# First stage's norm scale applied behind its products, in a two-layer encoder

## What was changed

Stage 0 transposes x itself. The norm gains of stage 0 are loaded as eight rows of 128, transposed to columns (`gain_cols`), and multiplied in, eight blocks apart, where the transposed x is copied out of PSUM. The norm's scale is applied behind the products: in the first pair as a per-partition scalar of the tanh and of the hidden product (half the scale, half its square); in pairs 1 to 10 by a multiplication of the summed gate and up tiles with a row of scales (`scale_row`), which TensorE spreads to all partitions from a diagonal. The first unit is issued in twelve parts, with the transposes of tile 1 between them. Ten products of a tile of ones stand at TensorE's start and eight before the first unit, where two of the identity stood. The gains and the identity are issued from ScalarE's queue, and the halves of the first gate unit stand each behind its tile of x.

```diff
...
-        ones = hid[0:1, 0, 0:P]
-        FIRST_GAIN = bank(UP, 2), bank(UP, 3)
+
+
+        ones, gain_rows = att[:, 2, :], att[0:KT, 3, :]
+        diagonal, scale_row = att[:, 0:2, :], lg[:, 0, :]
+        half_scale, half_square = nw[:, 0, 0:NT], nw[:, 1, 0:NT]
+        GAIN_TURNED, SCALE_ROW = bank(Y, 3, 0, KT), bank(Y, 1, 0, S)
         lru_conv = xs[:, 0, 0:512].rearrange("p (t s) -> p t s", t=2)
...
             def load_pre(s):
-                if s:
-                    sp.wait_ge(xs_ready, quarter(s - 1, 1, 1) + 1)
+                if s > 1:
+                    sp.wait_ge(xs_ready, xs_number(s - 1, 1, 1) + 1)
                 l, part = divmod(s, 3)
...
-            sp.dma_start(gains[0:1, 0, :], a["ffn1_norm_pre"][0:1, :]).then_inc(gain_loaded, 16)
-            load_x(0)
-            sp.dma_start(ident[:, :], consts["ident"][:, :]).then_inc(ident_loaded, 16)
-            for h in range(2):
+            def load_first(h):
                 sp.dma_start(cols(0, raw)[:, 4 * h:4 * h + 4, :],
                              a["ffn1_w_gate"][0, HALF * h:HALF * h + HALF, 0:UC].rearrange("(k p) n -> p k n", p=P)).then_inc(raw_loaded[0] if h else first_loaded, 16)
+
+            load_x(0)
+            load_first(0)
             load_x(1)
+            load_first(1)
             load_cols(1, a["ffn1_w_up"], 0, 0)
...
                 for _ in range(n):
-                    nc.tensor.matmul(bank(Y, 1, 0, P), ident[:, :], ident[:, :], start=True, stop=True)
+                    nc.tensor.matmul(bank(Y, 1, 0, P), ones, ones, start=True, stop=True)
...
-                pe.wait_ge(xs_ready, quarter(s, t, h) + 1)
+                src = xs if s else x
+                if s:
+                    pe.wait_ge(xs_ready, xs_number(s, t, h) + 1)
+                else:
+                    pe.wait_ge(x_loaded[t][h], 16)
                 for kt in range(4 * h, 4 * h + 4):
                     tr = nc.tensor.transpose(UP[:, 1024 * t + P * kt:1024 * t + P * kt + P],
-                                             xs[:, t, kt * P:(kt + 1) * P], ident[:, :])
+                                             src[:, t, kt * P:(kt + 1) * P], ident[:, :])
                 tr.then_inc(xs_turned, 1)
...
-            def first_unit(t):
+            def first_unit(t, half, product):
                 dst, tok = bank(Y, 2 * t, 0, UC), slice(t * P, t * P + P)
-                h, o = cols(0, whi), cols(0, wlo)
-                for half in range(2):
-                    part = range(4 * half, 4 * half + 4)
+                w, level = ((whi, 0), (wlo, 0), (whi, 1))[product]
+                if product == 0:
                     pe.wait_ge(hi_ready if half else first_hi, 1)
                     pe.wait_ge(xT_hi, quarter(0, t, half) + 1)
-                    for kt in part:
-                        nc.tensor.matmul(dst, xT[:, kt, 0, tok], h[:, kt, :], start=kt == 0, stop=False)
+                elif product == 1:
                     pe.wait_ge(lo_ready if half else first_lo, 1)
-                    for kt in part:
-                        nc.tensor.matmul(dst, xT[:, kt, 0, tok], o[:, kt, :], start=False, stop=False)
+                else:
                     pe.wait_ge(xT_lo, quarter(0, t, half) + 1)
-                    for kt in part:
-                        mm = nc.tensor.matmul(dst, xT[:, kt, 1, tok], h[:, kt, :], start=False, stop=kt == KT - 1)
-                mm.then_inc(unit_used if t else tok_first, 1)
+                first, last = half == product == 0, half == 1 and product == (2 if t else 1)
+                for kt in range(4 * half, 4 * half + 4):
+                    mm = nc.tensor.matmul(dst, xT[:, kt, level, tok], cols(0, w)[:, kt, :], start=first and kt == 0, stop=last and kt == KT - 1)
+                if last:
+                    mm.then_inc(unit_used if t else tok_first, 1)
...
             def enter_first():
-                pe.wait_ge(gain_loaded, 16)
                 pe.wait_ge(ones_set, 1)
-                for h in range(2):
-                    nc.tensor.matmul(FIRST_GAIN[h], ones, gains[0:1, 0, feature_half(h)], start=True, stop=True).then_inc(gain_spread, 1)
+                keep_clock(10)
+                pe.wait_ge(gain_loaded, 16)
                 pe.wait_ge(ident_loaded, 16)
-                keep_clock(2)
+                nc.tensor.transpose(GAIN_TURNED, gain_rows, ident[0:KT, 0:KT]).then_inc(gain_turned, 1)
                 turn(0, 0, 0)
                 turn(0, 0, 1)
-                first_unit(0)
-                pe.wait_ge(consts_loaded, 32)
-                nc.tensor.matmul(UP[0:8, 0:SHIFTS], table[:, :], onehot[:, :], start=True, stop=True).then_inc(vec_done, 1)
+                keep_clock(8)
+                first_unit(0, 0, 0)
+                first_unit(0, 0, 2)
                 turn(0, 1, 0)
                 turn(0, 1, 1)
-                first_unit(1)
+                first_unit(0, 0, 1)
+                first_unit(1, 0, 0)
+                first_unit(1, 0, 1)
+                first_unit(0, 1, 0)
+                first_unit(0, 1, 2)
+                first_unit(1, 0, 2)
+                first_unit(1, 1, 0)
+                first_unit(0, 1, 1)
+                first_unit(1, 1, 1)
+                first_unit(1, 1, 2)
+                pe.wait_ge(consts_loaded, 32)
+                nc.tensor.matmul(UP[0:8, 0:SHIFTS], table[:, :], onehot[:, :], start=True, stop=True).then_inc(vec_done, 1)
                 second_unit(0)
                 second_unit(1)
+                for t in range(NT):
+                    pe.wait_ge(scale_ready, t + 1)
+                    mm = nc.tensor.matmul(SCALE_ROW[:, t * P:t * P + P], ones, diagonal[:, t, :], start=True, stop=True)
+                mm.then_inc(scale_spread, 1)
...
                 act.wait_ge(xs_turned, quarter(s, t, h) + 1)
+                if s == 0:
+                    act.wait_ge(gain_ready, 1)
+                    for kt in range(4 * h, 4 * h + 4):
+                        ins = A.activation(xT[:, kt, 0, t * P:t * P + P], UP[:, 1024 * t + P * kt:1024 * t + P * kt + P], ACT.Copy,
+                                           scale=gain_cols[:, kt:kt + 1])
+                    ins.then_inc(xT_hi, 1)
+                    return
                 A.activation(xT[:, 4 * h:4 * h + 4, 0, t * P:t * P + P],
...
             def enter_first():
-                for t in range(NT):
-                    for h in range(2):
-                        square_x(0, t, h)
-                    norm_root(0, t, PRE)
-                    if t == 0:
-                        split_first(0)
-                        turned_hi(0, 0, 0)
-                        turned_hi(0, 0, 1)
-                        split_first(1)
+                square_x(0, 0, 0)
+                turned_hi(0, 0, 0)
+                turned_hi(0, 0, 1)
+                split_first(0)
+                square_x(0, 0, 1)
+                norm_root(0, 0, PRE)
+                turned_hi(0, 1, 0)
+                split_first(1)
+                turned_hi(0, 1, 1)
                 split(1)
                 for h in range(2):
-                    turned_hi(0, 1, h)
+                    square_x(0, 1, h)
+                norm_root(0, 1, PRE)
...
                         act.wait_ge(unit_used, ffn_unit(s, "up", 0) + 1)
-                    A.activation(tanh[:, t, :], bank(Y, 2 * t, 0, UC), ACT.Tanh, scale=0.5).then_inc(tok_tanh, 1)
+                    if s == 0:
+                        act.wait_ge(scale_ready, t + 1)
+                    A.activation(tanh[:, t, :], bank(Y, 2 * t, 0, UC), ACT.Tanh, scale=half_scale[:, t:t + 1] if s == 0 else 0.5).then_inc(tok_tanh, 1)
...
                     lead()
-                    act.wait_ge(gate_sum, pair_number(s, i) + 1)
+                    act.wait_ge(gate_sum if s else gate_scaled, pair_number(s, i) + 1)
                     if i == 1:
...
+            act.dma_start(gain_rows, a["ffn1_norm_pre"][0:1, :].rearrange("a (k p) -> (a k) p", p=P)).then_inc(gain_loaded, 16)
+            act.dma_start(ident[:, :], consts["ident"][:, :]).then_inc(ident_loaded, 16)
             load_root_table()
...
             def weigh_x(s, t, h):
-                if s:
-                    dve.wait_ge(pre_loaded, 16 * s)
-                    dve.wait_ge(x_half, quarter(s - 1, t, h) + 1)
-                    gain = gains[:, 0, feature_half(h)]
-                else:
-                    dve.wait_ge(gain_spread, h + 1)
-                    gain = FIRST_GAIN[h]
+                dve.wait_ge(pre_loaded, 16 * s)
+                dve.wait_ge(x_half, quarter(s - 1, t, h) + 1)
                 V.scalar_tensor_tensor(xs[:, t, feature_half(h)], x[:, t, feature_half(h)], rs[:, t, PRE:PRE + 1],
-                                       gain, ALU.mult, ALU.mult).then_inc(xs_ready, 1)
+                                       gains[:, 0, feature_half(h)], ALU.mult, ALU.mult).then_inc(xs_ready, 1)
...
                 tok = slice(t * P, t * P + P)
+                if s == 0:
+                    for kt in range(4 * h, 4 * h + 4):
```

(93 more changed lines are left out.)

## The computation

```python
def rms_norm(x, g):
    xf = x.astype(jnp.float32)
    y = xf * lax.rsqrt(jnp.mean(xf * xf, axis=-1, keepdims=True) + EPS)
    return (y * g.astype(jnp.float32)).astype(x.dtype)

def swiglu(h, w_gate, w_up, w_down):
    return (jax.nn.silu(h @ w_gate) * (h @ w_up)) @ w_down

for l in range(DEPTH):
    h = rms_norm(x, ffn1_norm_pre[l])
    h = swiglu(h, ffn1_w_gate[l], ffn1_w_up[l], ffn1_w_down[l])
    x = x + 0.5 * rms_norm(h, ffn1_norm_post[l])
    ...
```

## The kernel as it stood

| what | value |
|---|---|
| time, median of 3 runs | 961.98 us (961.67 to 962.05) |
| the profiled execution's own time | 960.49 us, span 958.7 us |
| TensorE busy | 946.5 us, 99% |
| VectorE busy | 655.7 us, 68% |
| ScalarE busy | 525.2 us, 55% |
| chain that ended last | PE 86%, DVE 7%, ACT 3%, DMA 2%, issue 1% |

### Its profile

The page is one execution under the profiler, slowest core; times in us unless marked ns, Lnnn a source line. Parts: engine busy times, 40 slices in busy tenths (PEclk is TensorE's granted clock), DMA queues, the critical chain, the costliest instruction groups (busy, mean ns, idle before and its releaser), DMA issues.

```text
span 958.7 us, 13061 instructions
## 1 busy us (share of the span) xinstructions
PE 946.5 (99%) x5322; PEld 822.2 (86%) x5322; DVE 655.7 (68%) x927; ACT 525.2 (55%) x691; POOL 25.2 (3%) x44
## 2 busy tenths in 40 slices
PE   8999999999999999999999999999999999999997
PEld 6888888879987888888888888888899888888886
DVE  6865856686788865656687676657768887665664
ACT  6545445557775644544556444445687665544542
POOL 0310000000000003000000000000000000000000
PEclk9999999999999999999999999999999999999999
DMA  9688555446524767565466656655553266565541
GB/s 300 197 262 285 191 178 196 153 160 235 174 91 132 243 222 216 179 203 189 137 209 215 229 176 189 204 178 188 187 196 132 96 209 202 181 204 186 182 169 45
DMA packets 131613, 180.30 MB, mean 188 GB/s; under 512 B 4081, under 2 KB 114809, under 8 KB 131554
## 3 DMA queue, kind: packets, MB, share of 16 engines
q1 hardware_dynamic: 129362, 175.72, 56.0%
q0 software_dynamic: 2192, 3.76, 1.8%
HBM read 178.40 MB, written 2.63 MB: 189 GB/s over the span
## 4 chain that ended last, share of the span: by engine, by line
PE 86%; DVE 7%; ACT 3%; DMA 2%; issue 1%; SPq 0%; DVEq 0%
PE UP L418 30%; PE Y L445 23%; PE UP L423 16%; PE UP L705 7%; PE Y L433 2%; DMA raw<-in_ffn_w_up 2%; DVE wlo L1092 1%; PE Y L473 1%; ACT junk L811 1%; PE Y L475 1%; PE Y L479 1%; PE UP L453 1%; DVE xs L1156 1%; DMA raw<-in_w_in 1%; DVE x L1161 1%
## 5 line engine op out<-in xcount | busy, mean ns | idle before, releaser
L1092 DVE TENSOR_TENSOR wlo<-raw,whi 128x2048 fp32r<-128x2048 f32 x152 | 348.0, 2291 | 148.7 <-ACT whi L794 148.6
L794 ACT ACTIVATE whi<-raw 128x2048 fp32r<-128x2048 f32 x159 | 304.1, 1913 | 106.4 <-DMA raw<-in_ffn_w_gate 79.8
L418 PE MATMUL UP<-xT,whi 128*128 128x512 f32 x1280 | 304.7, 390 | 0.0
L418 PEld LDWEIGHTS UP<-xT,whi 128*128 128x128 f32 x1280 | 237.4, 188 | 47.5
L445 PE MATMUL Y<-whi,yT 128*128 128x512 f32 x736 | 206.5, 391 | 0.0
L423 PEld LDWEIGHTS UP<-xT,wlo 128*128 128x128 f32 x1280 | 164.1, 191 | 6.2
L423 PE MATMUL UP<-xT,wlo 128*128 128x256 f32 x1280 | 166.0, 283 | 0.0
L445 PEld LDWEIGHTS Y<-whi,yT 128*128 128x128 f32 x736 | 135.1, 188 | 25.7
L445 PE MATMUL Y<-wlo,yT 128*128 128x512 f32 x368 | 113.6, 390 | 0.0
L886 ACT ACTIVATE gate_small<-UP 128x512 f32<-128x512 f32 x40 | 23.8, 595 | 112.3 <-PE UP L423 112.3
L705 PE MATMUL UP<-xT,whi 128*128 128x256 f32 x448 | 82.2, 285 | 0.0
(11 more groups left out here) (200 smaller groups left out, 776.2 us busy)
## 6 DMA issues: line engine op xcount, KB each, us to landing
raw<-in_ffn_w_up SPq DMA_DIRECT2D x44, 1024.0 KB, 5.3
raw<-in_ffn_w_down SPq DMA_DIRECT2D x44, 1024.0 KB, 5.0
raw<-in_ffn_w_gate SPq DMA_DIRECT2D x43, 1024.0 KB, 5.4
raw<-in_w_in SPq DMA_DIRECT2D x20, 1024.0 KB, 5.6
raw<-in_w_out SPq DMA_DIRECT2D x8, 1024.0 KB, 5.0
gains<-in_ffn_norm_post SPq DMA_DIRECT2D x4, 512.0 KB, 5.8
shift_scratch<-shift_rows POOLq DMA_DIRECT2D x1, 1536.0 KB, 13.1
gains<-in_ffn_norm_pre SPq DMA_DIRECT2D x3, 512.0 KB, 6.5
```

The source lines that it names most:

```text
L418: nc.tensor.matmul(bank(UP, b + c), h[:, kt, c * P:c * P + P], xT[:, kt, :, :].rearrange("p h s -> p (h s)"), start=kt == 0, stop=False, s ...
L794: A.activation(whi[:, k % RING, :], raw[:, k % RING, :], ACT.Copy).then_inc(hi_ready, 1)
L1092: V.tensor_tensor(wlo[:, k % RING, :], raw[:, k % RING, :], whi[:, k % RING, :].bitcast(F32), ALU.subtract).then_inc(lo_ready, 1)
```

## Forecast, written ahead of the run

The first 26 us were taken as bound by a chain of loads, splits and products; starting the first feature unit 1.4 to 2.7 us sooner, with nothing lost later, gave 959.9 us, range 958.7 to 961.3.

## On the chip

About level: a run takes 0.23% less time than it did.

The kernel after takes 958.06 us, median of 22 runs (957.5 to 959.13). The kernel before, run beside it, has a median of 960.55 us over 22 runs (958.79 to 962.75); its first three runs, 961.67 to 962.05, lie in the upper part of that spread. Without these three the mean of before is 960.31 us, and the mean of after is 958.05. The ratio of the runs taken side by side is 0.9977, 95% interval 0.9971 to 0.9983: 0.23% faster, about 2.2 us. The profiled execution of the kernel after took 957.9 us, with a span of 956.1 us.

The account below looks back on a forecast made before the run.

Parts of the forecast that it names:

- A gain of 1.4 to 2.7 us at the first feature unit: End of the entry: the first feature unit was to start at 23.0 to 24.3 us, where it was 25.70.
- The 20 instructions of ones: TensorE's start: ones products run from about 1 us, end at 6 to 7 us, and later work runs at the fast rate.
- The first product: TensorE at the entry: starts at about 10 us, hardly other than 9.71, as the first weight split stands behind two narrow-operation groups.
- the up split: ScalarE at the entry: reaches its split of the up weights at 14.3 to 15.7 us.
- the low part: ScalarE's low part of the split up weights: put at 18.5 to 19.9 us.
- the second unit: Unit ahead of the first feature unit: done at 22.5 to 23.8 us, then 0.5 us for spreading the scale.
- 0.65 us of idle time of TensorE: Before tile 1's transposes: goes, with 0.55 us behind them, since tile 1 no longer waits for its norm.
- VectorE's 1.4 us more in each pair: Ten pairs of the first stage: added work lies off the path, as VectorE idles 9.68 us at a time there.
- The load order: Entry loads: the up load is issued 0.8 us earlier, as three issues move or go.
- The narrow copies on ScalarE: Entry: sixteen narrow operations replace four wide ones, on VectorE too; about 0.9 us for four against 0.55.
- The strongest way to a slower kernel: Entry: warm-up products delay transposes, rate stays slow, up split at 18 us, feature unit 27 us, time 963.2 us; slower 0.05.

## Review

### Why the gain at the entry came as forecast and the time did not

**The main cause.** Two parts of the change are worth little alone and 1.6 us together. With the deferred scale but no products of ones the first feature unit starts at 25.71 us (before: 25.70) and the time is 0.9996 of before (0.9984 to 1.0008). With all 18 products of ones, and two more where the identity stood, but the old norm chain it starts at 25.41 us, ratio 0.9994 (0.9985 to 1.0003). With both it starts at 24.34 us under the old loads, ratio 0.9980 (0.9970 to 0.9989), and at 24.13 us in the full change, ratio 0.9977. The reason is that the entry had two limits side by side, as the timeline of the kernel before shows:

```profile
13.26 0.99 PE L494 MATMUL Y<-wlo,xT 128*128 128x256 f32 x4
...
14.02 1.41 DVE L1171 SCALAR_TENSOR_TENSOR xs<-x,rs,UP 128x512 f32<-128x512 f32 x2
14.09 0.63 PE L497 MATMUL Y<-whi,xT 128*128 128x256 f32 x4
14.19 1.91 ACT L794 ACTIVATE whi<-raw 128x2048 fp32r<-128x2048 f32 x1 [0.85 <-DMA raw<-in_ffn_w_up]
...
14.65 0.81 PE L523 MATMUL UP<-prob 32*8 32x384 f32 x2
15.39 0.86 PEld L453 LDWEIGHTS UP<-ident,xs 128*128 128x128 f32 x8 [0.65 <-DVE xs L1171]
...
16.08 1.09 ACT L826 ACTIVATE xT<-UP 128x512 fp32r<-128x512 f32 x2
```

Token tile 1's transposes waited for VectorE's scaled x (from 14.02 us), and its copies on ScalarE (16.08 us) stood behind the up weights' split, which waited for its load until 14.19 us; and TensorE worked at half its rate until about 14 us (four products in 0.99 us, then in 0.63). Taking one away leaves the other. Not separated are the deferral itself and the new order of the first unit (twelve parts, with tile 1's transposes among them and the bias table behind): every run had both or neither.

**The sum for the entry.** A gain of 1.4 to 2.7 us at the first feature unit was forecast; the traces show 25.70 - 24.13 = 1.57 us, near the lower end. The single steps came early, not late. The 20 instructions of ones were to end at 6 to 7 us and ended at 5.5: the 0.305 us counted for each was the length of a group over four, and they follow each other every 0.21 us; the rate rose only at about 5.2 us, among the last of them. The first product was expected at about 10 us and came at 9.48; ScalarE was to reach the up split at 14.3 to 15.7 us and did at 14.14; the low part was to be ready at 18.5 to 19.9 us and was at 16.13 + 2.29 = 18.42. The gain is not larger because TensorE was then the limit, which the forecast had not counted. It let the second unit end 4 us behind the low part, and it ended 5.26 us behind it: TensorE's 36 products of the first unit from 12.46 us and the two products for the bias table ended at 17.7 us, when the high part of the up weights had been ready since 16.1. So the second unit was done at 23.68 us, late within the 22.5 to 23.8 forecast: an early start and an uncounted limit offset each other.

The forecast also misread a gap. It took away 0.65 us of idle time of TensorE ahead of tile 1's transposes. In the rows above that is idle time of the weight loads only; the products ran the bias table from 14.65 us. In the kernel after, the same 0.65 us stand behind the bias table at its new place:

```profile
17.67 1.96 PEld L521 LDWEIGHTS Y<-whi,xT 128*128 128x128 f32 x16 [0.65 <-issue]
```

**The mis-sized step: the time the gain was taken from.** The forecast took its 2.1 us from 961.98 us, the median of three runs that agreed within 0.4 us. The kernel before spreads over 958.79 to 962.75 us in 22 runs, with a median of 960.55 us. So the level was 1.4 us too high, and the range, which had no term for it, missed 958.06 us by 0.6 us. In relative terms the forecast was 959.9 / 961.98 = 0.9978, and 0.9977 was measured. That these agree is in part luck: the forecast put all of its 2.1 us into the entry, where the traces show 1.57 us, and had nothing for what made up the rest.

**A term that was missing: the spread of the kernel before.** The entry's 1.57 us is less than the 2.2 us by which the runs side by side differ. The rest lies in what changes from run to run: the spread is 4.0 us before and 1.6 us after. The ones narrow it: with the ones added to the kernel before and nothing else changed, ten of eleven runs lay within 1.02 us, against 3.34 us for the kernel before beside them; with the ones removed from the kernel after the range went from 1.6 to 3.3 us. What fits, and is not shown, is that the moment at which TensorE becomes fast differs from run to run; with early ones it comes ahead of all work that counts. The runs with only the first ten ones show what the rate is worth there: 957.4 us in two runs that kept it, 959.4 to 960.8 in nine that lost it. None of the longest runs of the kernel before was traced, so that late loads have a share in its spread too is not excluded: one such load, which put the start of stage 1 back by 1.2 us, was seen in its profile, and in none of the seven others.

The Trainium skill, "TensorE: Matmul & The Clock Gate", section "What's actually happening", says that the monitor which releases the clock is free-running and is not reset when a kernel starts, so the transition moves from run to run, by about 500 ns either way. The spreads here (3.3 us without ones, 1.6 us with them) agree with it in kind. In size they are larger: a move by 1 us in all, at half the rate, would be worth 0.5 us, an estimate from that page's figure. No run here shows the moment twice for one kernel.

**Added work and loads.** That VectorE's 1.4 us more in each pair would cost nothing held: VectorE's busy time rose from 655.7 to 668.7 us, and the transposes of stage 1 follow the first feature unit by 178.28 us in the kernel after, 178.26 us in a kernel without that work (before, with nine ones). The load order was listed as a gain without a size; undoing it cost 0.21 us. The narrow copies on ScalarE were put at about 0.9 us for four, a little too low; in the trace eight take 2.18 us, 0.27 us each, and four alone 1.15 us. The Trainium skill, "ScalarE: Activation LUTs", section "What ACT_TABLE_LOAD costs", gives about 186 ns plus 0.833 ns an element, 93 ns more for a per-partition operand and 93 ns of overlap back to back; for 128 elements that is an estimate of 0.29 us each, and the trace's 0.27 us is near it.

The strongest way to a slower kernel was that the ones hold the transposes back and the rate stays slow, with the up split only at 18 us and the feature unit at 27. The ones did hold the transposes back, from 4.76 us without ones to 5.61 us with them, at no cost, as the first product came at 9.5 us either way: it waited for the split of the first gate weights. The price of a slow rate was set too high as well: with no ones at all ScalarE split the up weights at 15.47 us and the feature unit started at 25.71; with the rate lost behind the first ten ones it was 15.44 and 26.22.

### What to carry to other kernels

An entry with a waiting chain and a slow TensorE has two limits side by side, and a trial of either remedy alone can show nothing (0.9994 and 0.9996 here, both within noise of 1, and 0.9980 together): try them together before either is dropped. Idle products have to reach close to the real work: ten that stopped 2.8 us short of it lost the rate in nine of eleven runs, while a further eight that left 0.99 us idle kept it. For a change of a few tenths of a per cent, measure the spread of the kernel before over some twenty runs first; three that agree within 0.4 us can lie 1.4 us above the median.

### What the runs showed of the hardware

- After ones and transposes without a break from 1.07 us, an idle gap of 2.77 us on TensorE was enough to bring the granted clock from 1.00 to 0.50, the 1.2 GHz level, until shortly before 15.6 us (0.53 over 14.0 to 15.6); eight 256-column products took 2.08 us there and 1.22 us in the kernel after. In two of eleven runs it was not lost, by their times and mean clock.
- In the first microseconds the granted clock of the profile does not show the low level. In the kernel after without ones it reads 1.00 from 9.5 to 12 us, while the same eight products take 2.07 us, as long as at a granted 0.50. For an entry the duration of the products has to be read, not the clock. The window (stretch, busy us with instruction counts of PE, PEld, DVE, ACT and POOL, granted clock, DMA share, GB/s):

```profile
9.50:12.00 2.50, 2.46 (x11) 2.46 (x12) 2.17 (x8) 0.90 (x3) 0.00 (x0) 1.00 1.10 358
```

- The up weights of unit 1, with the same loads in the same order, were awaited until 14.19 us in one kernel and 13.99 us in another, and were in by 13.32 us in a third.
